# One slot less between the level chain's engines in a GLA head's hand-written schedule

## Chip, cores, metric

The kernel runs on one core of one Trainium2 chip. The metric is the device time of one execution in microseconds.

## What is computed

One layer of a hybrid decoder trunk on x of shape (1, 1024, 2048) float32: RMSNorm, one combined input projection, three groups of heads (12 heads of dilated window attention, 8 heads of forgetting attention, 4 heads of gated linear attention, GLA), SiLU gates, one output projection, residual add. The change lies in the GLA heads. The reference computes a head in chunks of 64:

```python
def step(state, inp):
    qc, kc, vc, ac = inp
    bc = jnp.cumsum(ac, axis=1)
    diff = bc[:, :, None] - bc[:, None, :]
    decay = jnp.exp(jnp.where(tri[None, :, :, None, None], diff, -jnp.inf))
    attn = jnp.einsum('bthd,bshd,btshd->bhts', qc, kc, decay)
    o = (jnp.einsum('bhts,bshv->bthv', attn, vc)
         + jnp.einsum('bthd,bhdv->bthv', qc * jnp.exp(bc), state))
    b_last = bc[:, -1]
    new_state = (state * jnp.exp(b_last)[..., None]
                 + jnp.einsum('bshd,bshv->bhdv', kc * jnp.exp(b_last[:, None] - bc), vc))
    return new_state, o
```

The kernel works in tiles of 128 positions. Within a tile it builds the triangle of decayed scores in 7 levels (`LEVELS`): level l splits the tile into blocks of 2^l and covers the pairs whose query lies in the odd block and whose key in the even block before it, with both decays taken from the edge between the two blocks.

## The kernel before

Weights and activations are split into a high and a low part in fp32r, and each product is three matmuls (high-high, high-low, low-high). The input projection is done in groups of 128 output columns; a group has four weight quarters (`kq`), and each quarter two halves of the sequence (`th`), so a group has 8 slots. In each slot TensorE runs `half_quarter`: 12 matmuls of 128x512. In front of it, each slot runs the side work that the schedule puts there, called `steps`.

A GLA head spans 3 groups, 24 slots, numbered 0 to 23 in `G_...` and `G_LEVEL`. Each engine has its own program, in order, and they meet by semaphores; the slot number of an engine says only where in its own order a step stands. ScalarE's and VectorE's order has, at each even slot, the rounding of a coming weight quarter: ScalarE `w_hi` (`split_hi`, L719), which waits until TensorE is done with the quarter before the current one (`quarter_done`), and VectorE `w_lo` (`split_lo`, L1064), which waits for `w_hi`. Both stand ahead of the slot's steps. Only buffers of two quarters exist.

The steps of one level l in a head:

- VectorE, slot 7 + l: two differences into `g_t[:, l % 2]` (L1180, L1181), after POOL has done the products of the level two before (`gla_kl`).
- ScalarE, slot 7 + l: exp of that half of `g_t` (L839).
- POOL, no slots, in order of levels: `q_level` (L671) and `k_level` (L674), after the exp and after TensorE's products of two levels before (`gla_lv`).
- TensorE, slot 9 + l: 8 products of 96x128 by 96x64 into PSUM bank 6 or 7 (L1538), after POOL's two products and the puts of levels up to l - 2 (`gla_put`).
- VectorE: `put_level` (L1227), a predicated copy of the bank into `weights_t` (named logit_bias in the trace), after TensorE's products. For l = 0 to 5 at slot 9 + l, for l = 6 at slot 16.

Ahead of them, at slot 4, the gate: two matmuls, on ScalarE the scaling of q, then a chain of ScalarE and VectorE instructions up to the scan `g_b`. At slot 12 TensorE turns v (L1550) and ScalarE copies it out. At slot 13 VectorE subtracts for the carry (L1188), at slot 14 ScalarE takes two exps for `q_carry` and `k_carry`, which POOL then multiplies. At slot 17 TensorE turns `k_carry` (L1558); it waits for all 8 puts of the head, since it writes banks 6 and 7. The state follows at slot 18, the output at 20, the store at 23. The four heads run one after the other, then the attention pairs, then the output projection.

Of the kernel before, what the change touches and what calls it, by code (L numbers as in the profile page):

```python
# [47 lines left out]
LEVELS = 7  # L48
# [21 lines left out]
G_GATE, G_TURN_V, G_CARRY, G_TURN_K, G_STATE, G_Z, G_OUT, G_NORM, G_FINAL = 4, 12, 14, 17, 18, 19, 20, 21, 23  # L70
G_LEVEL = [7 + l for l in range(LEVELS)]
# [63 lines left out]
def blocks(ap, b):  # L135

    return ap.rearrange("p (n u r) -> p n u r", u=2, r=b)


def build(nc, x, norm_g, w_in, a_q_gain, a_k_gain, b_q_gain, b_k_gain, fox_bias,  # L140
# [10 lines left out]
    with ExitStack() as ctx:  # L151
# [907 lines left out]
        def _(dve):  # L1059
# [89 lines left out]
            def gla_steps(c, slot):  # L1149
# [23 lines left out]
                for l in range(LEVELS):  # L1173
                    if slot == G_LEVEL[l]:
# [4 lines left out]
                        dve.wait_ge(gla_kl, n - 1 if l >= 2 else LEVELS * c)  # L1179
                        dve.tensor_tensor(ev[:, :, 1, :], bv[:, :, 1, :], edge, ALU.subtract).then_inc(gla_diff, 1)  # L1180
                        dve.tensor_tensor(ev[:, :, 0, :], edge, bv[:, :, 0, :], ALU.subtract).then_inc(gla_diff, 1)  # L1181
                for l in range(LEVELS - 1):
                    if slot == G_LEVEL[l] + 2:
                        put_level(c, l)
                if slot == G_CARRY - 1:
                    dve.wait_ge(gla_kl, LEVELS * (c + 1) - 1)
                    bt = g_b[:].rearrange("p (t q) -> p t q", t=NT)
                    dve.tensor_tensor(g_t[:, 1, :].rearrange("p (t q) -> p t q", t=NT),  # L1188
                                          bt[:, :, P - 1:P].broadcast_to([C_DK, NT, P]), bt, ALU.subtract)\
                                              .then_inc(gla_ldiff, 1)  # L1190
                if slot == G_LEVEL[LEVELS - 1] + 3:
                    put_level(c, LEVELS - 1)
                if slot == G_STATE:
                    for t in range(1, NT):
# [30 lines left out]
            def put(dst, mask, data):  # L1225
                dve.reg_add(levels_put, levels_put, 1)
                dve.copy_predicated(dst, mask.bitcast(I32), data).then_inc(gla_put, 1)  # L1227

            def put_level(c, l):
                b = 1 << l  # L1230

                dve.wait_ge(gla_put, levels_put)
                dve.wait_ge(gla_lv, LEVELS * c + l + 1)
                put(blocks(weights_t, b)[:, :, 1, :].rearrange("p (t n) r -> p t n r", t=NT),
                    level_mask[:, l, :].rearrange("p (n r) -> p n r", r=b).unsqueeze(1).broadcast_to([P, NT, HEAD // b, b]),
                    banks[6 + l % 2].rearrange("p (t n r) -> p t n r", t=NT, r=b))

            def gla_head(c):
                for g in range(HEAD_GROUPS):
                    group(C_ALONE + HEAD_GROUPS * c + g, lambda slot: gla_steps(c, 8 * g + slot))  # L1240
# [208 lines left out]
        def _(pe):  # L1449
# [63 lines left out]
            def gla_steps(c, slot):  # L1513
# [13 lines left out]
                        mm = pe.matmul(turned[:, at], g_k[:, at], g_q[:, at], start=True, stop=True)  # L1527
                    mm.then_inc(gla_diag, 1)
                for l in range(LEVELS):
                    if slot == G_LEVEL[l] + 2:  # L1530
                        n = LEVELS * c + l

                        pe.wait_ge(gla_put, 8 * c + l if l >= 2 else 8 * c)
                        pe.wait_ge(gla_kcopy, 2 * c)
                        pe.wait_ge(gla_ql, n + 1)
                        pe.wait_ge(gla_kl, n + 1)
                        for t in range(NT):
                            mm = pe.matmul(banks[6 + l % 2][:, t * HEAD:(t + 1) * HEAD],  # L1538
                                           k_level[:, l % 2, t * P:(t + 1) * P],
                                           q_level[:, l % 2, t * HEAD:(t + 1) * HEAD], start=True, stop=True)  # L1540
                        mm.then_inc(gla_lv, 1)
# [45 lines left out]
            def gla_head(c):  # L1587
                for g in range(HEAD_GROUPS):
                    group(C_ALONE + HEAD_GROUPS * c + g, lambda slot: gla_steps(c, 8 * g + slot))
# [182 lines left out]
```

## Time and profile before

| | |
|---|---|
| median of 3 runs | 2348.68 us (2348.13 to 2350.62) |
| time of the profiled execution | 2350.62 us |
| its span, first to last instruction | 2348.8 us |
| TensorE, VectorE, ScalarE, POOL busy | 96%, 42%, 37%, 10% of the span |
| mean granted TensorE clock | 0.982 of full speed |
| the four GLA heads | from about 270 to 680 us of the span |

The 1.8 us between span and time lie around the instructions. A matmul's own row can be longer than its pitch, since matmuls are pipelined; lengths of TensorE's stretches are best read from start to start. In a timeline row the first number is the start, the second the duration, and the bracket at the end the idle time of the engine before it and what ended it.

### The profile page before, as it was taken

How to read it: one execution, taken by the hardware profiler on the slowest of the kernel's cores; microseconds unless marked ns; L12 is line 12 of the kernel's file. 1: busy time of each engine (PE TensorE's matmuls, PEld its weight loads, DVE VectorE, ACT ScalarE, POOL GpSimd, SP SyncE). 2: the span in 40 equal slices, each digit the busy share in tenths (PEclk: the TensorE clock that was granted, in tenths of full speed). 3: DMA queues.
4: the chain of work that ended last, by engine and by line, in shares of the span. 5: the costliest groups of instructions: out<-in, count | busy, mean ns of one | idle time of the engine just before them, and what ended most of it. 6: DMA issues, size and time to landing. Idle time of an engine off the chain costs nothing.

```text
span 2348.8 us, 30442 instructions
## 1 busy us (share of the span) xinstructions
PE 2252.6 (96%) x11056; PEld 1831.7 (78%) x11056; DVE 979.8 (42%) x1628; ACT 863.7 (37%) x1457; POOL 236.6 (10%) x137
## 2 busy tenths in 40 slices
PE   4999999999989999999999999999999988999999
PEld 3788887878877788778877878888888866778887
DVE  5511154453534544444454444444444456432122
ACT  5211234433344444444444444434444444321110
POOL 0100041431411000101000000100000010000000
PEclk8999999999999999999999999999999989999999
DMA  5122223133232221222112221222222225332233
GB/s 173 47 76 71 82 77 92 50 95 94 64 87 69 69 80 57 70 67 76 59 57 76 67 79 48 95 68 72 71 76 85 76 109 173 126 135 81 86 121 139
DMA packets 185433, 199.26 MB, mean 85 GB/s; under 512 B 15672, under 2 KB 134456, under 8 KB 184208
## 3 DMA queue, kind: packets, MB, share of 16 engines
q1 hardware_dynamic: 168640, 167.84, 23.5%
q10 hardware_dynamic: 16720, 30.45, 3.5%
q8 instruction: 46, 0.75, 0.1%
q14 instruction: 27, 0.22, 0.0%
HBM read 148.86 MB, written 49.38 MB: 84 GB/s over the span
## 4 chain that ended last, share of the span: by engine, by line
PE 82%; DVE 4%; issue 4%; DMA 4%; ACT 3%; SPq 1%; POOL 1%; ACTq 0%; DVEq 0%; POOLq 0%
PE acc L1462 17%; PE acc L1464 16%; PE acc L1463 16%; PE scores L1631 3%; PE turned L1643 3%; PE pv L1656 3%; PE pv L1655 3%; PE scores L1628 2%; DMA w_raw<-in_w_out_dram 1%; PE pv L1538 1%; PE acc L1735 1%; PE acc L1736 1%; PE acc L1737 1%; PE turned L1736 1%; PE scores L1736 1%
## 5 line engine op out<-in xcount | busy, mean ns | idle before, releaser
L1462 PE MATMUL acc<-act_hi,w_hi 128*128 128x512 f32 x1856 | 752.0, 405 | 0.0
L1464 PE MATMUL acc<-act_hi,w_lo 128*128 128x512 f32 x1856 | 727.7, 392 | 0.0
L1463 PE MATMUL acc<-act_lo,w_hi 128*128 128x512 f32 x1856 | 727.4, 392 | 0.0
L1064 DVE TENSOR_TENSOR w_lo<-w_raw,w_hi 128x512 fp32r<-128x512 f32 x233 | 188.2, 808 | 669.5 <-ACT w_hi L719 668.9
L1462 PEld LDWEIGHTS acc<-act_hi,w_hi 128*128 128x128 f32 x1856 | 350.8, 189 | 87.2 <-issue 11.0
L1464 PEld LDWEIGHTS acc<-act_hi,w_lo 128*128 128x128 f32 x1856 | 350.4, 189 | 77.4
L1463 PEld LDWEIGHTS acc<-act_lo,w_hi 128*128 128x128 f32 x1856 | 351.1, 189 | 67.0
L719 ACT ACTIVATE w_hi<-w_raw 128x512 fp32r<-128x512 f32 x233 | 146.8, 630 | 358.2 <-PE acc L1464 285.1
L948 ACT ACTIVATE prob<-prob,neg_max 128x128 f32<-128x128 f32 (+7 forms) x160 | 124.4, 778 | 292.3 <-DVE neg_max L1295 292.3
L1311 DVE TENSOR_TENSOR pt_lo<-turned,pt_hi 128x128 fp32r<-128x128 f32 (+7 forms) x160 | 120.8, 755 | 187.3 <-ACT pt_hi L956 186.9
L696 POOL TENSOR_TENSOR q_st<-raw,q_st 64x1024 fp32r<-64x1024 f32 x20 | 55.0, 2750 | 1147.4 <-ACT q_st L926 1147.4
L1656 PE MATMUL pv<-pt_lo,v_st 128*128 128x128 f32 x720 | 170.2, 276 | 0.0
L1655 PE MATMUL pv<-pt_hi,v_st 128*128 128x128 f32 x720 | 162.0, 265 | 1.2 <-DVE pt_lo L1311 1.2
L956 ACT ACTIVATE pt_hi<-turned 128x128 fp32r<-128x128 f32 (+7 forms) x160 | 103.5, 647 | 150.6 <-PE turned L1643 149.3
L1655 PEld LDWEIGHTS pv<-pt_hi,v_st 128*128 128x128 f32 x720 | 138.6, 193 | 8.2 <-DVE pt_lo L1311 1.6
L1656 PEld LDWEIGHTS pv<-pt_lo,v_st 128*128 128x128 f32 x720 | 138.6, 193 | 6.0
L752 ACT ACTIVATE stage<-acc 128x512 f32<-128x512 f32 x116 | 69.3, 598 | 189.8 <-PE acc L1464 189.8
L1295 DVE CUSTOM_DVE_ANT_0 prob<-scores,logit_bias 128x128 f32<-128x128 f32 (+7 forms) x160 | 119.8, 749 | 6.9 <-PE scores L1631 6.7
L1433 DVE TENSOR_TENSOR w_lo<-w_raw,w_hi 128x512 fp32r<-128x512 f32 x48 | 33.3, 693 | 213.4 <-ACT w_hi L733 213.4
L733 ACT ACTIVATE w_hi<-w_raw 128x512 fp32r<-128x512 f32 x49 | 31.0, 632 | 229.0 <-PE side L1737 215.2
L1643 PE MATMUL turned<-ident,prob 128*128 128x128 f32 x720 | 109.3, 279 | 3.8 <-DVE prob L1305 3.8
L1631 PE MATMUL scores<-k_lo,q_st 64*128 64x512 f32 (+1 forms) x240 | 106.0, 442 | 0.0
(245 smaller groups left out, 2804.4 us busy)
## 6 DMA issues: line engine op xcount, KB each, us to landing
w_raw<-in_w_in_dram SPq DMA_DIRECT2D x232, 256.0 KB, 2.8
proj_scratch<-stage ACTq DMA_DIRECT2D x116, 256.0 KB, 2.1
w_raw<-in_w_out_dram SPq DMA_DIRECT2D x94, 256.0 KB, 3.0
raw<-proj_scratch SPq DMA_DIRECT2D x20, 512.0 KB, 3.3
x_tile<-in_x_dram SPq DMA_DIRECT2D x8, 1024.0 KB, 4.9
raw<-mixed_scratch SPq DMA_DIRECT2D x16, 512.0 KB, 4.4
res<-in_x_dram SPq DMA_DIRECT2D x24, 256.0 KB, 5.7
out_dram<-res SPq DMA_DIRECT2D x24, 256.0 KB, 3.0
```

What stands on the lines that cost most here:

```text
L719: act.activation(w_hi[:, slot, :], w_raw[:, slot, :], ACT.Copy).then_inc(hi_done, 1)
L948: act.activation(prob[:, j % 2, 0:n], prob[:, j % 2, 0:n], ACT.Exp, scale=-1.0, bias=neg_max[:, j:j + 1], accum_out=denom[:, j:j + 1]).the ...
L1064: dve.tensor_tensor(w_lo[:, slot, :], w_raw[:, slot, :], w_hi[:, slot, :].bitcast(F32), ALU.subtract)\
L1295: dve.tensor_tensor_reduce(out=prob[:, j % 2, 0:n], in0=scores[:, 0:n], in1=bias, scale=1.0, scalar=3e38, op0=ALU.add, op1=ALU.min, accum_ ...
L1311: dve.tensor_tensor(pt_lo[:, 0:n], turned[:, 0:n], pt_hi[:, 0:n].bitcast(F32), ALU.subtract)\
L1462: pe.matmul(bank[th][:], hi, xh, start=first, stop=False)
L1463: pe.matmul(bank[th][:], hi, xl, start=False, stop=False)
L1464: mm = pe.matmul(bank[th][:], lo, xh, start=False, stop=end)
L1631: mm = pe.matmul(scores[:, c0:c1], q_st[own, h, i * P:(i + 1) * P], k_lo[own, c0:c1], start=False, stop=True)
L1643: mm = pe.transpose(turned[:, at], prob[:, j % 2, at], ident[:])
L1655: pe.matmul(o, v_st[:, h, t, :], pt_hi[:, at], start=(t == 0), stop=False)
L1656: mm = pe.matmul(o, v_st[:, h, t, :], pt_lo[:, at], start=False, stop=(t == i))
```

## The change

The puts of levels 0 to 5 move from VectorE's slot 9 + l to slot 8 + l, behind the differences of level l + 1 in the same slot; that of level 6 moves from slot 16 to slot 14 (`G_CARRY`). TensorE's products of level l move from slot 9 + l to slot 8 + l. Nothing else moves.

```diff
@@ -1179,16 +1179,15 @@
                         dve.wait_ge(gla_kl, n - 1 if l >= 2 else LEVELS * c)
                         dve.tensor_tensor(ev[:, :, 1, :], bv[:, :, 1, :], edge, ALU.subtract).then_inc(gla_diff, 1)
                         dve.tensor_tensor(ev[:, :, 0, :], edge, bv[:, :, 0, :], ALU.subtract).then_inc(gla_diff, 1)
-                for l in range(LEVELS - 1):
-                    if slot == G_LEVEL[l] + 2:
-                        put_level(c, l)
+                        if l >= 1:
+                            put_level(c, l - 1)
                 if slot == G_CARRY - 1:
...
-                if slot == G_LEVEL[LEVELS - 1] + 3:
+                if slot == G_CARRY:
                     put_level(c, LEVELS - 1)
@@ -1527,7 +1526,7 @@
                 for l in range(LEVELS):
-                    if slot == G_LEVEL[l] + 2:
+                    if slot == G_LEVEL[l] + 1:
                         n = LEVELS * c + l
```

## Rows read from the trace of the kernel before

**Rows 1.** The page: busy time by engine; the chain that ended last, by engine.
```profile
PE 2252.6 (96%) x11056; PEld 1831.7 (78%) x11056; DVE 979.8 (42%) x1628; ACT 863.7 (37%) x1457; POOL 236.6 (10%) x137
...
PE 82%; DVE 4%; issue 4%; DMA 4%; ACT 3%; SPq 1%; POOL 1%; ACTq 0%; DVEq 0%; POOLq 0%
```

**Rows 2.** TensorE's waits, 270 to 680 us: total us, times, longest.
```profile
PE pv L1538 <- POOL k_level L674: 6.7, 3, 3.0
PE turned L1527 <- ACT g_qk L828: 3.3, 3, 1.2
PE pv L1558 <- DVE logit_bias L1227: 2.4, 4, 0.7
PE side L1538 <- POOL k_level L674: 1.0, 1, 1.0
```

**Rows 3.** Timeline of TensorE in head 1, around levels 0 and 1.
```profile
402.55 0.39 PE L1464 MATMUL acc<-act_hi,w_lo 128*128 128x512 f32 x1
404.77 1.97 PE L1538 MATMUL pv<-q_level,k_level 96*128 96x64 f32 x16 [1.83 <-POOL k_level L674]
406.55 0.48 PE L1462 MATMUL acc<-act_hi,w_hi 128*128 128x512 f32 x1
...
410.96 1.90 PE L1538 MATMUL side<-q_level,k_level 96*128 96x64 f32 x16
```

**Rows 4.** Timelines of TensorE and VectorE, head 1, up to slot 17.
```profile
439.27 0.39 PE L1464 MATMUL acc<-act_hi,w_lo 128*128 128x512 f32 x1
...
441.99 0.39 PE L1464 MATMUL acc<-act_hi,w_lo 128*128 128x512 f32 x1
443.04 0.55 PE L1558 MATMUL pv<-ident,g_v 96*128 96x96 f32 x4 [0.66 <-DVE logit_bias L1227]
...
441.66 0.69 DVE L1064 TENSOR_TENSOR w_lo<-w_raw,w_hi 128x512 fp32r<-128x512 f32 x1 [8.46 <-ACT w_hi L719]
442.27 0.71 DVE L1227 COPY_PREDICATED logit_bias<-level_mask,pv 128x512 f32<-128x512 int32 x1
```

**Rows 5.** TensorE by windows: window, length, busy (instructions), granted clock, DMA share, GB/s.
```profile
406.00:414.00 8.00, 8.00 (x41) 0.79 0.48 122
...
678.00:686.00 8.00, 2.62 (x6) 0.62 0.67 197
```

**Rows 6.** Timeline of POOL, head 1: levels 0, 1 and 2.
```profile
403.14 1.49 POOL L674 TENSOR_TENSOR k_level<-g_qk,g_t 96x512 f32<-96x512 f32 x1
...
409.03 1.50 POOL L674 TENSOR_TENSOR k_level<-g_qk,g_t 96x512 f32<-96x512 f32 x1
410.49 1.27 POOL L671 TENSOR_TENSOR q_level<-g_qk,g_t 96x512 f32<-96x512 f32 x1
```

**Rows 7.** Timelines of ScalarE, VectorE and POOL, head 1: chain of level 3.
```profile
411.25 0.63 ACT L719 ACTIVATE w_hi<-w_raw 128x512 fp32r<-128x512 f32 x1 [2.57 <-PE acc L1464]
414.78 1.06 ACT L839 ACTIVATE g_t<-g_t 96x1024 f32<-96x1024 f32 x1 [2.90 <-DVE g_t L1181]
...
411.91 1.63 DVE L1064 TENSOR_TENSOR w_lo<-w_raw,w_hi 128x512 fp32r<-128x512 f32 x1 [3.09 <-ACT w_hi L719]
413.46 0.68 DVE L1180 TENSOR_TENSOR g_t<-g_b 96x512 f32<-96x512 f32 x1
...
415.77 0.71 DVE L1180 TENSOR_TENSOR g_t<-g_b 96x512 f32<-96x512 f32 x1
416.42 1.74 DVE L1181 TENSOR_TENSOR g_t<-g_b 96x512 f32<-96x512 f32 x1
...
415.91 1.69 POOL L671 TENSOR_TENSOR q_level<-g_qk,g_t 96x512 f32<-96x512 f32 x1 [2.92 <-ACT g_t L839]
417.57 1.74 POOL L674 TENSOR_TENSOR k_level<-g_qk,g_t 96x512 f32<-96x512 f32 x1
```

**Rows 8.** Timeline of TensorE, head 0, slot 12: the turning of v.
```profile
323.40 0.83 PE L1550 MATMUL scores<-ident,g_v 96*128 96x96 f32 x8
324.07 0.82 PE L1550 MATMUL turned<-ident,g_v 96*128 96x96 f32 x8
```

## The prediction

> **What bounds the kernel now.** I read the page's shares first: TensorE is busy for 96% of the span and carries 82% of the chain that ended last [rows 1]. So the end moves by what TensorE loses or gains between two instructions, and nothing else. The change touches only the four GLA heads, so I then read TensorE's waits over that stretch [rows 2]: it waits for level products of POOL 4 times (6.7 + 1.0 us in all, the longest 3.0) and 4 times, about 0.7 each, for the last level's `put` on VectorE before it turns the carried keys (slot 17). The rest of a head is full. Head 1 serves as the pattern; of the others one waits 1 us longer at level 0, one the same, and one waits 1.0 us at level 1 instead.
>
> In head 1 [rows 3], the products of level 0 start at 404.77, 2.0 us after the last projection matmul could have been followed (402.55 + 0.23). They take 1.78 to the next projection matmul (406.55). Level 1 starts at 410.96. One slot of projection (12 matmuls) takes 441.99 - 439.27 = 2.72 us at full clock [rows 4]. A slot with a level in it is thus 4.5 us; that is the pace TensorE asks of the level chain. After the wait the granted clock falls to the lower level (1.2 GHz): 0.79 as the mean of 8 us [rows 5], that is 0.21 x 8 / 0.5 = 3.4 us at half clock, or 1.7 us lost. That happened behind an idle of 2.0 us.
>
> The chain of a level is: difference on VectorE (2 instructions), exp on ScalarE, two products on POOL, then TensorE, then `put` on VectorE.
>
> **The change, part by part.** No instruction is added or removed. The puts move up one VectorE slot (the last, two) and the level products one TensorE slot. SP's queue is untouched.
>
> *1. Level 0 is asked for one slot earlier.* POOL's product for it ends at 403.14 + 1.49 = 404.63 [rows 6], and nothing above it (scan, difference, exp) moves. TensorE now arrives before slot 8's projection instead of after it, so it waits 2.72 us more. Is the half slot got back by level 1? POOL's product for level 1 ends at 409.03 + 1.50 = 410.53; TensorE would arrive at 404.77 + 1.78 + 2.72 = 409.3, or about 410.9 with the clock down. So level 1 starts near 410.96, where it starts today, with one slot of projection less done. Not got back: **+2.72 us a head**.
>
> *2. put 0 now stands before difference 2.* It waits for TensorE's level 0 (to 406.8), so difference 2 moves from before to after it and runs to about 409.3, inside POOL's level 1 (until 410.53). Rows of both together exist: difference 4's second half takes 1.74 instead of the first half's 0.71, and POOL's pair beside it 1.69 + 1.74 instead of the 1.50 of level 1 and the 1.27 of level 2 [rows 6, 7]. I take +0.3 us for level 1, between 0 and 0.9. Exp 2 then ends at about 410.5, when POOL comes free anyway; level 2 is not late.
>
> By the Trainium skill (SBUF — State Buffer, section "Who interferes with whom") a VectorE tensor_tensor with both inputs in SBUF and a POOL operation that reads SBUF exclude each other for a whole instruction. The trace agrees [rows 7]: the 1.74 us one stands beside POOL's 1.69 us one. If both halves of difference 2 were shut in between POOL's two products, this part would be 1.2 instead of 0.3 us, and the whole about 4 us more, 2381.
>
> *3. Level 3 (VectorE slot 10, TensorE slot 11).* Here is the main cost besides the first. The even VectorE slots begin with the split of a weight quarter: `split_lo` waits for ScalarE's `w_hi`, and that for TensorE to have finished the quarter before. So difference 3 can't be earlier than the end of slot 9's projection, whatever the order asks. Length of the chain from there [rows 7]: quarter done to `w_hi` 411.25 - 410.96 = 0.29; w_hi to w_lo 0.66; w_lo 1.55 (411.91 to 413.46), of which I count 0.60, the pitch of the same instruction with POOL quiet (442.27 - 441.66 [rows 4]); difference and start of exp 414.78 - 413.46 = 1.32; exp 1.13; POOL's pair 3.40 (415.91 to 419.31), counted at 3.1 since part of the overlap with difference 4 goes; to TensorE 0.14. Sum 7.24. Today TensorE covers that with level 1, slot 10, level 2 and slot 11 (9.0 us). After the change it has only level 2 and slot 10 between the same two points: 1.78 + 2.72 = 4.5. **Wait 2.7 us**; 2.1 with POOL quiet (two of 1.27 [rows 6]), 3.7 with w_lo as slow as today.
>
> *4. Level 5 (VectorE slot 12, TensorE slot 13)* has the same chain from the end of slot 11's projection. TensorE's cover is larger by the turning of v at slot 12 (two groups of eight transposes, 0.67 each by start to start [rows 8]), 5.84 us. Chain about 6.9. **Wait 1.1 us**, 0.5 to 1.7.
>
> Levels 4 and 6 stand at odd VectorE slots: POOL takes each back to back with the level before it, so it is ready 7.2 + 2.7 = 9.9 us after the same quarter's end, and TensorE comes at 4.5 + 2.7 + 4.5 = 11.7 or later; level 2 is ready at about 413.1 and asked for at 415.5. Behind the puts on VectorE stand the next split (slots 10, 12, 14), which waits for TensorE's later quarter anyway, and the next difference, counted above.
>
> *5. put 6 moves from slot 16 to slot 14.* Today it stands behind the w_lo of slot 16 (441.66, put at 442.27) and TensorE waits from 442.2 to 443.04 for it [rows 4], 0.7 by the wait's own row [rows 2]. After the change it is done two slots earlier. The carried keys, two products of POOL behind the last level, are not what slot 17 waits for today, and TensorE's later arrivals only help them. **-0.7 us a head.**
>
> *6. Clock.* Today each head pays one fall of 1.7 us. The new wait of 2.7 us at level 3 is longer than the 2.0 us behind which the clock falls today, so I count one more fall a head; about half of it lies under the wait for level 5. +0.9, between 0 and 3.4 (two falls). The level 0 wait of 4.7 us has a neighbour in 678 to 686, where TensorE is busy for 2.62 of 8 us: the clock's mean was 0.62 [rows 5], longer low than here; part falls into the idle, part under the wait for level 1. I count that into the upper end only.
>
> **Sum** a head: 2.7 + 0.3 + 2.7 + 1.1 - 0.7 + 0.9 = 7.0 us, four heads **+28 us** on the profiled execution's own 2350.6 us. That one is 1.9 us above the median of the three runs, 2348.7; on the median I forecast **2377 us** (+1.2%). All behind slot 17 is relative to TensorE's arrival, and full, so it shifts without absorbing. Lower ends together: 2.7 + 0 + 2.1 + 0.5 - 0.8 + 0 = 4.5, +18 (2367). Upper ends: 2.7 + 0.9 + 3.7 + 1.7 - 0.6 + 3.4 = 11.8, +47 (2396).
>
> **Rivals.**
> *A, the lost slot alone.* The wait for levels 3 and 5 is hidden, because without today's collisions with POOL, and with the quarter's half finished sooner, the chain of level 3 is down to TensorE's 4.5 us. Then (2.7 - 0.7) x 4 = +8: 2357. Against it: even the uncontended durations add up to 6.6 us. Chance 0.1.
> *B, faster.* TensorE's earlier arrival at level 0 costs nothing, since POOL's product is ready at slot 8, and with no wait there the clock does not fall: -(0.7 + 1.7) x 4 = -10, 2339. It decides if the product is ready 4.7 us earlier than today against TensorE, before 400.1. One head has no wait at level 0 today [rows 2], but asked one slot (2.7 us) sooner that one would need 2.7 us of slack as well. Chance 0.03.
> *C, no change to speak of.* The half slot is absorbed by waits for the carries and POOL's products further on, and only the 0.7 us of put 6 goes: -3, 2346. For it speaks that the gate of the next head also waits 3.3 us for the scaled q [rows 2]; against it, that this wait counts from the store of the head before and moves with it. Chance 0.05.
> *D, the clock.* Each longer wait pulls the clock down for longer (0.62 for 8 us [rows 5]), and levels 3 and 5 each bring a fall: 7.0 + 3.5 or more, about +45: 2394. Chance 0.17.
> *My forecast* as summed, 2363 to 2389: chance 0.65.
>
> **How the numbers follow.** The range 2357 to 2394 holds the forecast's part and half of A's and D's, a little over 8 in 10. A difference of 0.2% (4.7 us) is about what this kernel's measurement can tell. Slower by more: forecast, A and D, 0.92. Within: most of C, 0.05. Faster: B, 0.03.
>
> **What the profile after would show.** Right: TensorE's wait for POOL at level 0 grows to 4.5 to 6 us in each head; two new waits for POOL at level 3 (about 2.7) and level 5 (about 1); the wait of slot 17 for the put gone; VectorE idle before put 0 to 2, released by TensorE; stretches of granted clock 0.5 behind level 3. Heads get 6 to 8 us longer each, and everything behind the heads keeps its length. Wrong, if level 3 starts right behind slot 10's projection (A), or if the growth at level 0 is less than a slot (B, C); also if the waits are as said and the added low clock is nearer to 7 us a head than 3 (D).

## The result and the profile after

The changed kernel takes 2391.4 us (median of 4 runs, 2390.3 to 2393.3) against 2349.7 us for the kernel before in the same comparison. The ratio is 1.0175, with a 95% interval from 1.0162 to 1.0190: about 42 us slower, where 28 were forecast. The direction was right, and so were the places and lengths of the new waits; nearly half of the loss is low clock behind these waits, of which the sum held only a small part. The page of the profile after:

```profile
PE 2276.0 (95%) x11056; PEld 1849.9 (77%) x11056; DVE 970.3 (41%) x1628; ACT 863.4 (36%) x1457; POOL 230.1 (10%) x137
...
PE 79%; issue 6%; DVE 5%; DMA 4%; ACT 3%; POOL 2%; SPq 1%; ACTq 0%; DVEq 0%; POOLq 0%
```

Against [rows 1], TensorE is busy 23.4 us longer (2276.0 against 2252.6) with the same 11056 matmuls, so some of them ran slower; the span grew by 43.0 us, from 2348.8 to 2391.8, so the other 19.6 us are idle time.

TensorE's waits after, 270 to 740 us, which answer to [rows 2] (line numbers behind the edit are one lower: L1537 are the level products, L1461 to L1463 the projection):

```profile
PE pv L1537 <- POOL k_level L674: 14.4, 4, 5.8
PE side L1537 <- POOL k_level L674: 13.9, 8, 2.4
...
PE turned L1526 <- ACT g_qk L828: 3.5, 3, 1.4
```

Twelve waits for POOL instead of four, 28.3 us instead of 7.7, and the four waits of slot 17 for the last put are gone. That is 20.6 - 2.4 = 18 us more of TensorE's waiting, for 42 us of time. The timeline of TensorE in head 1 tells where the rest is:

```profile
417.53 3.12 PE L1537 MATMUL pv<-q_level,k_level 96*128 96x64 f32 x16 [2.89 <-POOL k_level L674]
420.41 0.77 PE L1461 MATMUL acc<-act_hi,w_hi 128*128 128x512 f32 x1
...
425.34 1.89 PE L1537 MATMUL side<-q_level,k_level 96*128 96x64 f32 x16
...
429.90 1.90 PE L1537 MATMUL pv<-q_level,k_level 96*128 96x64 f32 x16
...
434.21 0.39 PE L1463 MATMUL acc<-act_hi,w_lo 128*128 128x512 f32 x1
437.01 2.22 PE L1537 MATMUL side<-q_level,k_level 96*128 96x64 f32 x16 [2.42 <-POOL k_level L674]
438.99 0.78 PE L1461 MATMUL acc<-act_hi,w_hi 128*128 128x512 f32 x1
...
443.23 1.90 PE L1537 MATMUL pv<-q_level,k_level 96*128 96x64 f32 x16
444.96 0.83 PE L1549 MATMUL scores<-ident,g_v 96*128 96x96 f32 x8
...
450.32 1.97 PE L1537 MATMUL side<-q_level,k_level 96*128 96x64 f32 x16 [1.09 <-POOL k_level L674]
452.10 0.65 PE L1461 MATMUL acc<-act_hi,w_hi 128*128 128x512 f32 x1
```

Each row with a bracket is a level that TensorE waits for: 0, 3 and 5. Behind each of them the first projection matmul takes 0.65 to 0.78 us instead of 0.48 as in [rows 3]. The windows of TensorE over the same head (length, busy, granted clock, DMA share, GB/s) show why:

```profile
414.00:422.00 8.00, 5.11 (x23) 0.76 0.61 181
...
422.00:430.00 8.00, 8.00 (x40) 0.82 0.16 36
430.00:438.00 8.00, 5.58 (x38) 1.00 0.13 33
438.00:446.00 8.00, 8.00 (x50) 0.79 0.00 0
446.00:454.00 8.00, 6.91 (x39) 0.89 0.13 34
454.00:462.00 8.00, 8.00 (x42) 0.90 0.13 33
```

The clock falls to 1.2 GHz behind all three waits. Behind level 3 it costs 0.21 x 8 = 1.7 us, behind level 5 (0.11 + 0.10) x 8 = 1.7 us, behind level 0 (0.24 + 0.18) x 8 = 3.4 us.

The same reading over all of 270 to 730 us (1 less the granted clock, summed over windows of 1 us) gives 37.5 us lost to the low clock after the change and 13.7 before: 24 us more. With the 18 us of waits that is the 42 us of the loss.

The chain that makes level 3 late (ScalarE, VectorE, POOL, head 1), as in [rows 7]:

```profile
430.19 0.63 ACT L719 ACTIVATE w_hi<-w_raw 128x512 fp32r<-128x512 f32 x1 [4.68 <-PE acc L1463]
432.77 1.06 ACT L839 ACTIVATE g_t<-g_t 96x1024 f32<-96x1024 f32 x1 [1.96 <-DVE g_t L1181]
...
430.85 0.69 DVE L1064 TENSOR_TENSOR w_lo<-w_raw,w_hi 128x512 fp32r<-128x512 f32 x1 [2.17 <-ACT w_hi L719]
431.46 0.68 DVE L1180 TENSOR_TENSOR g_t<-g_b 96x512 f32<-96x512 f32 x1
...
433.91 1.74 POOL L671 TENSOR_TENSOR q_level<-g_qk,g_t 96x512 f32<-96x512 f32 x1 [5.83 <-ACT g_t L839]
435.62 1.24 POOL L674 TENSOR_TENSOR k_level<-g_qk,g_t 96x512 f32<-96x512 f32 x1
```

From the quarter's end at 429.90 to TensorE at 437.01 it is 7.11 us (forecast 7.24), and w_lo takes 0.61 by start to start, where 0.60 was assumed.

Since the stretches repeat, the rest of this text reads them in one table; its runs are described under Experiments. The heads are numbered 0 to 3. Each row is one head of one run, from start to start of TensorE's instructions: from the turning at slot 4 ("gate") to the products of level 0, from level to level, and from level 6 to slot 17. A level step with one slot of projection is 4.54 at full clock, with the turning of v 5.86. The last column is the sum over the four heads.

```
run                      gate-0   0-1   1-2   2-3   3-4   4-5   5-6  6-17 | head   4 heads
before, head 2           17.44   6.20  4.54  4.54  5.86  4.54  4.54  8.07 | 55.73  226.1
after, head 2            17.43   7.81  4.54  7.13  6.23  7.09  6.22  9.98 | 66.43  267.6
products only, head 3    17.42   7.82  4.55  7.51  7.82  7.09  4.60 10.80 | 67.61  272.3
puts only, head 2        17.51   6.34  6.22  4.56  5.84  4.54  4.54  7.26 | 56.81  229.6
last put only, head 3    17.46   5.93  4.62  4.54  5.86  4.54  4.54  7.26 | 54.75  222.1
steps first, head 3      17.43   7.78  4.54  4.54  5.08  5.90  5.34 10.05 | 60.66  244.9
fill level 3, head 2     17.41   7.83  4.54  7.17  4.64  7.09  4.60  9.98 | 63.26  254.8
fill level 0, head 3     18.49   5.38  4.62  7.11  6.20  7.10  4.63  9.98 | 63.51  260.8
fill all, head 2         20.02   4.54  4.58  7.11  4.62  7.12  4.63  9.98 | 62.60  249.9
both later, head 1       18.22   5.21  5.23  5.94  4.54  4.54  4.54  4.53 | 52.75  211.9
products later, head 2   19.81   4.54  4.54  5.84  4.54  4.54  4.54  4.54 | 52.89  212.7
later, gate filled, h. 2 18.17   5.16  5.24  5.94  4.54  4.54  4.54  4.53 | 52.66  210.1
```

After minus before over four heads is 41.5 us, nearly all of the 43.0 us between the two spans; from one head's slot 17 to the next gate it is 129.2 us for the three gaps together before and 129.3 after. Within head 2 the 10.7 us are: 1.61 at 0-1; 2.59 at 2-3 (the wait at level 3); 1.69 at 3-4 (6.23 against 4.54, since v is turned one step later); 1.23 at 4-5 (7.09 against 5.86, the wait at level 5); 1.68 at 5-6; and 1.91 at 6-17, which is one more slot of projection (2.72) less the wait for the last put (0.8). The four heads differ: they grew by 11.6, 10.7, 10.7 and 8.5 us.

### The profile page after: what moved, and what is told of

Read it like the earlier page. It is cut to its first block, busy times and chain, and to the rows that moved or that the text cites. A ratio compares the mean times of both kernels' runs of the same rounds, so it can differ in the third digit from the quotient of the medians.

```text
span 2391.8 us, 30427 instructions
## 1 busy us (share of the span) xinstructions
PE 2276.0 (95%) x11056; PEld 1849.9 (77%) x11056; DVE 970.3 (41%) x1628; ACT 863.4 (36%) x1457; POOL 230.1 (10%) x137
## 4 chain that ended last, share of the span: by engine, by line
PE 79%; issue 6%; DVE 5%; DMA 4%; ACT 3%; POOL 2%; SPq 1%; ACTq 0%; DVEq 0%; POOLq 0%
PE acc L1461 16%; PE acc L1463 15%; PE acc L1462 15%; PE scores L1630 3%; PE turned L1642 3%; PE pv L1655 3%; PE pv L1654 3%; PE scores L1627 2%; DMA w_raw<-in_w_out_dram 2%; POOL q_level L671 1%; PE acc L1734 1%; PE acc L1735 1%; PE acc L1736 1%; PE turned L1735 1%; PE scores L1735 1%
## 5 line engine op out<-in xcount | busy, mean ns | idle before, releaser
L1461 PE MATMUL acc<-act_hi,w_hi 128*128 128x512 f32 x1856 | 758.8, 409 | 0.0
L1463 PE MATMUL acc<-act_hi,w_lo 128*128 128x512 f32 x1856 | 731.8, 394 | 0.0
L1064 DVE TENSOR_TENSOR w_lo<-w_raw,w_hi 128x512 fp32r<-128x512 f32 x233 | 182.4, 783 | 673.5 <-ACT w_hi L719 673.1
L1461 PEld LDWEIGHTS acc<-act_hi,w_hi 128*128 128x128 f32 x1856 | 354.5, 191 | 88.2 <-issue 11.0
L1463 PEld LDWEIGHTS acc<-act_hi,w_lo 128*128 128x128 f32 x1856 | 353.6, 191 | 78.9
L1432 DVE TENSOR_TENSOR w_lo<-w_raw,w_hi 128x512 fp32r<-128x512 f32 x48 | 33.2, 692 | 213.4 <-ACT w_hi L733 213.4
```

Of the source, the lines that this page charges most:

```text
L1064: dve.tensor_tensor(w_lo[:, slot, :], w_raw[:, slot, :], w_hi[:, slot, :].bitcast(F32), ALU.subtract)\
L1461: pe.matmul(bank[th][:], hi, xh, start=first, stop=False)
L1463: mm = pe.matmul(bank[th][:], lo, xh, start=False, stop=end)
```

## Experiments

The cost of a run is given against the kernel before by its ratio, times 2350 us, since the kernel before came out at 2351 to 2352 us in these comparisons.

### One half of the change each

TensorE's products earlier, the puts where they were:

```diff
-                    if slot == G_LEVEL[l] + 2:
+                    if slot == G_LEVEL[l] + 1:
```

> The kernel before, with only TensorE's level products moved one slot ahead; the puts stay at VectorE's slots 9 + l and 16. Theory (the products are asked for a slot too early): the whole loss is here, and the gain at slot 17 is missing. TensorE waits for POOL at levels 0, 3 and 5 of each head as in the changed kernel, and for the last put at slot 17 as in the kernel before; 2349.7 + 41.8 + 3 = about 2394 us (2388 to 2398). Rival (the puts now ahead of the next difference hold VectorE up, and that makes levels 3 and 5 late): without the moved puts these two waits and their clock falls go, and only the lost slot and its clock remain, about 4.3 us a head, 2367 us.

Measured: 2398.1 us, ratio 1.0192 (1.0176 to 1.0207), +45 us, at the upper end of what the theory gave (44, up to 48). TensorE's waits there:

```profile
PE side L1538 <- POOL k_level L674: 15.5, 8, 2.8
PE pv L1538 <- POOL k_level L674: 15.3, 4, 5.8
...
PE pv L1558 <- DVE logit_bias L1227: 2.4, 4, 0.7
```

The same twelve waits as after, plus the four of slot 17. The earlier products alone make the loss; the rival, which put the waits of levels 3 and 5 down to the moved puts, is out.

The puts earlier, the products where they were (the other hunks of the diff alone):

> The kernel before, with only the puts moved (slot 8 + l, the last at slot 14); TensorE's products stay at slots 9 + l. Theory: the puts cost nothing where TensorE is as late as before, and slot 17's wait goes, 0.7 to 0.8 us a head: 2349.7 - 3 = 2346.7 us (2345 to 2349), with the wait for the last put gone from TensorE's rows. Rival (the puts hold VectorE up): differences 2 and later are late, levels 3 and 5 get waits of 1 to 3 us with a clock fall each, 2365 us or more.

Measured: 2355.5 us, ratio 1.0019 (1.0010 to 1.0028), +4.5 us instead of -3. Slot 17's wait did go (7.26 in the last step). But put 0 now pushes difference 2 into POOL's level 1. In this run the two halves and POOL's pair are:

```profile
511.06 1.62 DVE L1180 TENSOR_TENSOR g_t<-g_b 96x512 f32<-96x512 f32 x1
512.61 1.97 DVE L1181 TENSOR_TENSOR g_t<-g_b 96x512 f32<-96x512 f32 x1
...
510.62 1.52 POOL L671 TENSOR_TENSOR q_level<-g_qk,g_t 96x512 f32<-96x512 f32 x1 [2.92 <-ACT g_t L839]
512.08 1.95 POOL L674 TENSOR_TENSOR k_level<-g_qk,g_t 96x512 f32<-96x512 f32 x1
```

POOL's second product takes 1.95 instead of 1.50 [rows 6], and level 1 comes 6.34 us behind level 0 instead of 5.93 in the next run. That is the 0.3 us of the prediction's part 2, at 0.4. In heads 1 to 3 together step 0-1 grows by 1.0 us, of the 7.5 us by which the heads of this run exceed those of the next (229.6 against 222.1). The rest is scattered and partly open: 1.4 us in the low stretch behind level 0 of head 0, which is longer here; 1.2 at the gate of head 1; 1.3 at level 3, where heads 0 and 3 now wait 0.2 and 0.8 us; 0.7 at level 6 of head 0; and 1.6 in one more clock fall behind level 1. Such a fall isn't the puts' alone: behind waits for level 1 of 1.39, 1.56 and 1.57 us here it came in the first two, and in the next run behind one of three waits of 1.16 to 1.17.

The last put alone, one slot earlier, so that it no longer stands behind the split of slot 16:

```diff
-                if slot == G_LEVEL[LEVELS - 1] + 3:
+                if slot == G_LEVEL[LEVELS - 1] + 2:
                     put_level(c, LEVELS - 1)
```

> The kernel before, with only the put of level 6 one VectorE slot earlier (15 instead of 16), so ahead of the split that it stands behind today; everything else stays. Theory: slot 17's wait for it (0.7 us a head) goes and nothing is held up: 3 us less than before, as ratio 0.9988 (0.998 to 0.9995), and from level 6's products to slot 17 it is 7.26 us as in the run with all puts moved, instead of 8.07. The loss of that run then came from the other puts. Rival (the wait at slot 17 was covering another, or its loss pulls the clock elsewhere): ratio 1.0 or above.

Measured: 2348.7 us, ratio 0.9986 (0.9977 to 0.9995), -3 us, and 7.26 us from level 6 to slot 17, both as expected. This part of the change was a gain, and it did not need the others.

### Why levels 3 and 5

The changed kernel, with the steps of slots 10 and 12 ahead of the split on ScalarE and VectorE. VectorE's part is shown, ScalarE's is alike; `first` is true for slots 10 and 12 of a head:

```diff
             for slot in range(8):
+                if first(slot):
+                    steps(slot)
                 if slot % 2 == 0:
                     split_lo(s, slot // 2 + 1)
-                steps(slot)
+                if not first(slot):
+                    steps(slot)
```

> The changed kernel; on ScalarE and VectorE the steps of slots 10 and 12 come ahead of the rounding of the weight quarter (w_hi, w_lo) instead of behind it. Theory (levels 3 and 5 are late because their difference stands behind a split that waits for TensorE's quarter): both waits go, and the two clock falls behind them, 2.6 + 1.7 + 1.2 + 1.7 = 7.2 us a head; the level 0 part stays: 2391.4 - 29 = 2362.6 us (2358 to 2370). Rival (the puts, or POOL and VectorE in each other's way, make them late): nothing of that moves with the split, the time stays within 5 us of 2391.

Measured: 2370.8 us, ratio 1.0076 (1.0061 to 1.0091), +18 us: 23 to 24 of the 42 us are back, where 29 were expected. The waits:

```profile
PE pv L1545 <- POOL k_level L674: 18.2, 12, 5.8
...
PE side L1545 <- POOL k_level L674: 0.2, 1, 0.2
```

"side" is the bank of the odd levels: their waits are gone, from 13.9 to 0.2 us, and steps 2-3 and 4-5 are 4.54 and 5.90 instead of 7.13 and 7.09. The split ahead of the difference made them late. The theory left out the even levels: now level 4 and 6 are late by 0.5 to 0.8 us each (5.08 and 5.34 instead of 4.54). Their own difference still stands behind a split and a put, and POOL's pair for them takes 3.0 and 3.5 us. These short waits show no clock fall behind them.

### What the clock costs

The changed kernel, with matmuls in front of a wait that read constants and the activations, and whose result nobody reads, so that TensorE is busy while it waits. For level 3:

```diff
+                        if l == 3:
+                            pe.wait_ge(gla_sum, c + 1)
+                            for _ in range(10):
+                                pe.matmul(scores[:, 0:HALF], half_ones_r[:], act_hi[:, 0, 0:HALF], start=True, stop=True)
                         pe.wait_ge(gla_ql, n + 1)
                         pe.wait_ge(gla_kl, n + 1)
```

> The changed kernel, with 10 matmuls of 128x512 on constant operands, whose result nobody reads, in front of the wait at level 3 of each head; they lie within the 2.6 us that TensorE waits there. Theory (the wait costs twice: itself, and a fall of the clock of about 1.7 us behind it): the fall behind level 3 goes, the wait itself stays covered, 4 x 1.7 = 7 us less than the changed kernel's 2391.4: 2384.5 us (2381 to 2388). Rival (the stretch behind level 3 is long for another reason, the products or POOL and VectorE in each other's way): 2391.4 us within 2, or more.

Measured: 2378.0 us, ratio 1.0107 (1.0089 to 1.0125), +25 us: 16 less than the change, twice what was expected. In head 1:

```profile
431.54 2.43 PE L1537 MATMUL scores<-act_hi,half_ones_r 128*128 128x512 f32 x10
434.18 1.97 PE L1541 MATMUL side<-q_level,k_level 96*128 96x64 f32 x16 [0.21 <-POOL k_level L674]
...
438.81 1.90 PE L1541 MATMUL pv<-q_level,k_level 96*128 96x64 f32 x16
...
445.91 1.97 PE L1541 MATMUL side<-q_level,k_level 96*128 96x64 f32 x16 [1.10 <-POOL k_level L674]
450.52 1.90 PE L1541 MATMUL pv<-q_level,k_level 96*128 96x64 f32 x16
```

The products of level 3 come as late as without the fillers (7.18 us behind level 2 in this head, 7.11 without); only the 1.6 us behind them are gone (438.81 - 434.18 = 4.63 instead of 6.22). And the fall behind level 5 is gone too, though its wait of 1.10 us is still there (450.52 - 445.91 = 4.61). The granted clock from 438 us on, at 0.79 and 0.89 after the change:

```profile
438.00:446.00 8.00, 6.90 (x50) 1.00 0.14 35
446.00:454.00 8.00, 8.00 (x52) 1.00 0.06 10
```

So in these runs the wait at level 5 brings a fall only where one at level 3 has come before it. Not in each such head, though: in head 3 of the changed kernel the low stretch behind level 3 is twice as long (3-4 takes 7.67, and 3.4 us are lost), and level 5 has no fall (5-6 takes 4.60).

For level 0, the same with `l == 0` and 18 matmuls:

> The changed kernel, with 18 such matmuls (4.1 us) in front of the wait at level 0 of each head, which is 4.7 us or longer. Theory: the level 0 products no longer run at half clock, and level 1 is back at about 6.2 us behind level 0, where POOL's product bounds it, instead of 7.8: 4 x 1.6 = 6.5 us less, 2385 us (2381 to 2388). Rival (level 1 is late through POOL, since difference 1 and 2 collide with its products): 2391.4 us within 2.

Measured: 2386.9 us, ratio 1.0140 (1.0117 to 1.0163), +33 us, 8 less than the change, with an interval of 5 us to either side. Step 0-1 is 6.22, 4.54, 4.54 and 5.38 in the four heads, instead of 8.57 in head 0 and 7.8 in the others. Heads 1 to 3 give a part back ahead of it, gate-0 being 19.7, 20.1 and 18.5 instead of 17.4, since the fall behind the gate stretches the fillers beyond the wait. From the gate to level 1 all four are shorter by 0.6 to 2.3 us: it was the clock that made level 1 later than before, not POOL.

All three waits filled (18, 10 and 4 matmuls):

> The changed kernel, with such matmuls in front of the waits at level 0 (18), level 3 (10) and level 5 (4). Theory: all three falls of each head go, and what is left of the loss is the waits and the lost slot: 2391.4 - 4 x (1.6 + 1.7 + 1.7) = 2371 us (2367 to 2376), that is about +21 against the kernel before, which is what the prediction's terms without the clock give (24). Rival (waits alone make the loss): 2389 to 2393 us.

Measured: 2372.9 us, ratio 1.0089 (1.0071 to 1.0107), +21 us: 20 us less than the change, as the theory had it. The clock loses 13.6 us here, as much as before the change (13.7), so these 21 us are not low clock but, in the main, the lost slot and the waits. All steps behind levels 3 and 5 are 4.6. In heads 1 and 2 the clock falls behind the gate, so that the 18 fillers last longer than the wait they cover (gate-0 is 19.9 and 20.0 instead of 17.4, and 0-1 only 4.54). In head 0, where it doesn't, level 1 stands 18.72 + 6.22 = 24.94 us behind the gate, against 24.91 before, with one slot of projection less done: that slot is not got back even at full clock.

### One slot later instead

The kernel before, with products and puts of levels 0 to 5 one slot later:

```diff
-                    if slot == G_LEVEL[l] + 2:
+                    if slot == G_LEVEL[l] + 3:
...
-                    if slot == G_LEVEL[l] + 2:
+                    if slot == G_LEVEL[l] + 3:
```

The first is in VectorE's program, the second in TensorE's.

> The kernel before, with TensorE's products and the puts of levels 0 to 5 one slot later (slot 10 + l) instead of earlier; the last put stays at slot 16. Theory (what counts is how much work TensorE has ahead of each product, and each wait costs a clock fall too): the wait at level 0 (2 to 3 us) and its fall (1.7 us) go in each head, slot 17's wait stays: 8 + 4 x 1.7 = about 15 us less, 2335 us (2332 to 2342), granted clock near 1.0 through the heads. Rival (the order is at its best where it stands, since the carries behind level 6 come a slot later and slot 17 then waits for them): 2349.7 us within 4, or slower.

Measured: 2337.7 us, ratio 0.9941 (0.9926 to 0.9957), -14 us: faster than both kernels. The waits:

```profile
PE turned L1527 <- ACT g_qk L828: 3.4, 3, 1.2
...
PE side L1538 <- POOL k_level L674: 1.1, 2, 0.6
PE pv L1538 <- DVE logit_bias L1227: 0.7, 2, 0.5
PE pv L1538 <- POOL k_level L674: 0.3, 1, 0.3
```

The waits for POOL have shrunk from 7.7 to 1.4 us and the low clock costs 6.8 instead of 13.7. Level 6 to slot 17 is 4.5 us: neither the carried keys nor, against the expectation, the last put is waited for there.

The products alone one slot later:

> The kernel before, with only TensorE's level products one slot later (slot 10 + l), the puts as before (slots 9 + l, 16). Against the run in which both were a slot later. Theory (TensorE's cover decides, the puts' slot hardly): within 3 us of that run's 2337.7 us; its small waits for put 0 at level 2 (0.3 to 0.5 us in two heads) go. Rival (a put that waits for a product one slot later holds up the next split and difference): waits of 1 to 2 us for POOL at levels 1 to 3 with a clock fall each, 2345 us or more.

Measured: 2338.3 us, ratio 0.9945 (0.9927 to 0.9964): no difference from the run before it. Where TensorE comes late enough, the slot of the puts doesn't matter.

What is left there is a wait of 1.0 to 1.3 us for the scaled q at slot 4, with a fall behind it in two heads of the first of these runs and in three of the second. Five fillers in front of that wait:

> The kernel with products and puts one slot later (2337.7 us), with 5 matmuls of 128x512 on constant operands, whose result nobody reads, in front of TensorE's wait for the scaled q at slot 4 (1.0 to 1.2 us in three heads). Theory (each wait of about 1 us or more can bring a fall of the clock, worth 1.6 us): the falls behind slot 4 go, gate to level 0 is 18.2 us instead of 19.8 in two or more heads, 3 to 5 us less: 2333.5 us (2331 to 2337). Rival (these falls have nothing to do with the wait): 2337.7 us or up to 4 us more, since the added matmuls are then work.

Measured: 2335.7 us, ratio 0.9930 (0.9916 to 0.9943). Gate to level 0 is 18.1 to 18.2 in all heads, against 18.2 to 19.8 without fillers, so these falls are gone. But with TensorE earlier, levels 1 and 2 wait 0.3 to 0.5 us each (5.2 instead of 4.54), which takes back about half of it, and the time's interval overlaps with that of the run without fillers.

## Why the prediction came out as it did

*Part 1, the lost slot: right.* Gate to level 0 is 17.43 before and after, level 1 gets nothing back, and the step from level 6 to slot 17 carries one more slot of projection. The expected wait of 4.5 to 6 us at level 0 is found only in head 0 (5.8); in the others it is 2.9, since a clock fall behind the gate makes TensorE late and fills a part of the wait. The sum doesn't change by that.

*Part 2, difference 2 in POOL's way: the size was right, and it didn't matter in the changed kernel.* Alone it is 0.4 us (puts only). Together with the products moved, VectorE was the one that waited, and level 1 was no longer bound by POOL:

```profile
421.89 1.92 DVE L1180 TENSOR_TENSOR g_t<-g_b 96x512 f32<-96x512 f32 x1
...
421.76 1.50 POOL L674 TENSOR_TENSOR k_level<-g_qk,g_t 96x512 f32<-96x512 f32 x1
```

POOL's product started first and took its 1.50; the difference ended 0.55 us behind it. In the puts-only run it went both ways: the first half of difference 2 ended 0.54 us behind POOL's first product, POOL's second product, begun as that half ran, took 0.45 us more, and the second half ended 0.55 us behind it. The Trainium skill's rule (SBUF — State Buffer, "Who interferes with whom"), that contention on the shared port pair is an exclusive lock, agrees with both. The price it would have had with both halves shut in, 1.2 us, is found nowhere.

*Part 3, level 3: right.* Forecast 2.7, measured 2.6, by the chain named; undoing the order of split and difference removed it.

*Part 4, level 5: right.* Forecast 1.1, measured 1.2.

*Part 5, the last put: right*, 0.7 forecast, 0.8 measured, and 3 us as a change of its own.

*Part 6, the clock: here the sum failed.* It had +0.9 us a head; in heads 1 and 2 the clock cost 1.6 + 1.7 + 1.7 = 5.0. With the waits left and TensorE kept busy in them, the kernel is 20 us faster, also 5 us a head. Three things were mis-sized. The fall behind level 3 was counted once, with half of it under the wait for level 5; but that wait is measured from the end of TensorE's own quarter, and the fall delays the quarter as well, so nothing lies under it: 1.7 instead of 0.9. Level 5 with its wait of 1.1 us was given no fall of its own: it brings 1.7 in three heads of four. And the longer low stretch behind level 0 (3.4 us at 0.76 and 0.82 against 1.7 in [rows 5]) was put into the upper end only, as lying under the wait for level 1: it shows as 1.6 us in step 0-1. The 0.3 us that the sum had for part 2 did not appear. So 7.0 + (1.7 - 0.9) + 1.7 + 1.6 - 0.3 = 10.8, near the 10.7 of heads 1 and 2.

The time lies in the stated range only because that range took in half of rival D; it is above 2389 us, the end of the forecast's own part. D, "the clock", at 2394 us with a chance of 0.17, came nearest, and by the prediction's own sign (the waits as said, the added low clock nearer to 7 us a head than 3) it is D that the runs show: in head 1 the windows lose 8.5 us to the clock against 1.7 before, 1.7 of them behind the gate and covered by a shorter wait at level 0. The heads grew by 8.5 to 11.6 us, not by 6 to 8. The rows already held the hint: 0.62 as the mean of 8 us behind a long idle [rows 5]. And "each head pays one fall" held for three heads; head 3 lost 3.4 us behind the gate and 1.7 behind a wait of 1.0 us for level 1 even before.

Rival B's gain from an absent level 0 wait was real, but in the other direction of the edit: one slot later, not earlier, gives the 14 us.

## What to carry to other kernels

In a schedule written by slots, an earlier slot moves only the moment at which an engine asks; if the answer hangs on that engine's own progress (here the split that waits for TensorE's quarter), asking earlier takes away cover and makes the wait. Count between the two fixed points of such a chain how much work of the waiting engine is left, and try the slot later as well as the slot earlier. And price each new TensorE idle of a microsecond or more twice, once as the wait and once for the clock behind it, unless a run with the idle filled shows otherwise.

## What the runs showed of the hardware

A wait of TensorE of about 2.4 us is followed by some 3.4 us at 1.2 GHz, which costs 1.7 us, in three heads of the changed kernel, and by twice that in the fourth. The change added 18 us of waits in four heads and 24 us of low clock, most of it behind them. A wait of 1.0 to 1.1 us at level 5 is followed by a fall in three heads of four of the changed kernel, and in none when the wait at level 3 was filled with matmuls whose result nobody reads. So idle cost can be taken off a kernel with useless work: ten matmuls in each head, none of them shortening a wait, made the kernel 16 us faster. Why the falls behind the gate, and those behind waits of 1.2 to 1.6 us for level 1, come in some heads and not in others of the same execution stays open.
